# One more seven-product group in the last block of each MLP quarter, with the quarters written out

## The edit

In block 3 of every quarter three groups, at the places 2, 4 and 6, are fast, where two were, at 2 and 5. The pairs of `w_down` rows they use are 1, 3 and 7, so a third set of activation sums (`s_down_third`) is made in block 1. Where a fast group stands two places behind another, TensorE takes the product with `t4` fourth, not first (`sums_last`). VectorE and ScalarE follow another order in block 3, `t_of(0, 4)` stands one step later, and all loops over quarters are written out, with waits on constants.

```diff
-K_ORDER = ((0, 1, 2, 4, 3, 5, 6, 7),) * 3 + ((0, 1, 3, 2, 4, 7, 5, 6),)
-FAST_AT = ((4, 7), (4, 7), (4, 7), (2, 5))
-FAST_K = (3, 7)
+ORDER_4_7, ORDER_2_4_6 = (0, 1, 2, 4, 3, 5, 6, 7), (0, 2, 1, 4, 3, 5, 7, 6)
+QUARTER = ((ORDER_4_7, (4, 7)),) * 3 + ((ORDER_2_4_6, (2, 4, 6)),)
+UP_K, DOWN_K = (3, 7), (1, 3, 7)
+SCRATCH = 2048
...
+        s_down_third = sb("s_down_third", [P, 2, 4, P], F32R)
...
 # ScalarE, block 1 and block 3
                 right(1, 3)
+                s_hi(len(UP_K) + len(DOWN_K) * q, s_downs[0])
                 act_hi(1, 1)
...
                 fast(3, 2)
                 upper(3, 3)
-                upper(3, 4)
-                t_hi_of(3, 5)
-                fast(3, 5)
-                upper(3, 6)
+                fast(3, 4)
+                t_hi_of(3, 4)
+                upper(3, 5)
+                fast(3, 6)
+                t_hi_of(3, 6)
+                upper(3, 7)
                 p1_copy((q, 3, FF_BLOCKS * q + 3))
-                upper(3, 7)
-
-            quarter(0, 0)
-            with act.Fori(0, QUARTERS - 1) as i:
-                quarter(1, i)
+
+            for q in range(QUARTERS):
+                quarter(q)
...
 # VectorE, block 0, block 1 and block 3
-                t_of(0, 4)
                 lower(0, 1)
                 if q:
                     down_result(q - 1, 3, 0)
                     down_result(q - 1, 3, 1)
+                t_of(0, 4)
                 lower(0, 2)
...
                     act_lo(blk, 0)
+                    if blk == 1:
+                        s_sums(len(UP_K) + len(DOWN_K) * q)
                     lower(blk, 3)
+                    if blk == 1:
+                        s_lo(len(UP_K) + len(DOWN_K) * q, s_downs[0])
                     act_lo(blk, 1)
...
                 fast(3, 2)
-                x_to_sums(FF_BLOCKS * q + 2, 0, base=by_b)
                 lower(3, 3)
+                t_of(3, 4)
+                x_to_sums(FF_BLOCKS * q + 2, 0)
+                fast(3, 4)
+                t_lo_of(3, 4)
+                lower(3, 5)
                 down_result(q, 2, 0)
+                t_of(3, 6)
                 down_result(q, 2, 1)
-                lower(3, 4)
-                t_of(3, 5)
-                t_lo_of(3, 5)
-                fast(3, 5)
-                lower(3, 6)
+                fast(3, 6)
+                t_lo_of(3, 6)
                 lower(3, 7)
...
 # TensorE, fast_group
-                pe.wait_ge(t_lo_ready, fast_index(q, blk, at) + 1)
-                product(C21, a22, t4)
+                sums_last = at - 2 in fast_at(q, blk)
+                if not sums_last:
+                    pe.wait_ge(t_lo_ready, fast_index(q, blk, at) + 1)
+                    product(C21, a22, t4)
                 pe.wait_ge(lo_ready, n + 2)
                 product(C12, s4, b22).then_inc(fast_made, 1)
                 product(C11, a12, b21).then_inc(fast_made, 1)
...
                 product(P1, a11, b11).then_inc(fast_made, 1)
+                if sums_last:
+                    pe.wait_ge(t_lo_ready, fast_index(q, blk, at) + 1)
+                    product(C21, a22, t4)
                 product(P6, s2, t2).then_inc(fast_made, 1)
```

More of the change, by code:

```diff
@@ L141, in taken_at, with k_order, fast_at @@
     return 18 + b if b < 2 else end(b) + 3
-K_ORDER = ((0, 1, 2, 4, 3, 5, 6, 7),) * 3 + ((0, 1, 3, 2, 4, 7, 5, 6),)
-FAST_AT = ((4, 7), (4, 7), (4, 7), (2, 5))
-FAST_K = (3, 7)
-FASTS = sum(len(at) for at in FAST_AT)
+ORDER_4_7, ORDER_2_4_6 = (0, 1, 2, 4, 3, 5, 6, 7), (0, 2, 1, 4, 3, 5, 7, 6)
+QUARTER = ((ORDER_4_7, (4, 7)),) * 3 + ((ORDER_2_4_6, (2, 4, 6)),)
+UP_K, DOWN_K = (3, 7), (1, 3, 7)
+SCRATCH = 2048
+def k_order(q, blk):
+    return QUARTER[blk][0]
+def fast_at(q, blk):
+    return QUARTER[blk][1]
 GROUPS = KT // PK
@@ L199, in is_fast @@
         return False
-    _, blk, at, _ = ff_place(n)
-    return at in FAST_AT[blk]
+    q, blk, at, _ = ff_place(n)
+    return at in fast_at(q, blk)
 def plain(n):
@@ L209, in fast_index @@
 def fast_index(q, blk, at):
-    return FASTS * q + sum(len(f) for f in FAST_AT[:blk]) + FAST_AT[blk].index(at)
+    before = [divmod(b, FF_BLOCKS) for b in range(FF_BLOCKS * q + blk)]
+    return sum(len(fast_at(*b)) for b in before) + fast_at(q, blk).index(at)
 def last_fast(q, blk):
-    return fast_index(q, blk, FAST_AT[blk][-1])
+    return fast_index(q, blk, fast_at(q, blk)[-1])
 def freed_by(n):
@@ L373, in build @@
         gt_raw = [gt_raw_a[:], gt_raw_b[:]]
+        s_up = [s_up_two[:, :, u] for u in range(len(UP_K))]
+        s_downs = [s_down_two[:, :, 0], s_down_third[:], s_down_two[:, :, 1]]
         wf_raw, b_f = col[:, R_WF:R_BF], col[:, R_BF:R_ALL]
@@ L497, in _, with load @@
         def _(sp):
[L498 to L503, removed]
+            def load(n, src):
+                if n >= RING:
                     sp.wait_ge(lo_ready, n - RING + 1)
@@ L574, in load_ff @@
                     else:
-                        sp.wait_ge(lo_ready, base + (freed_by(n) + 1))
+                        sp.wait_ge(lo_ready, freed_by(n) + 1)
                     sp.dma_start(raw_f[:].rearrange("p (k s) n -> p k (s n)", k=PK), src).then_inc(fast_landed, 16)
                     return
-                sp.wait_ge(lo_ready, base + (freed_by(n) + 1))
+                sp.wait_ge(lo_ready, freed_by(n) + 1)
                 slot = plain(n) % RING
                 sp.dma_start(raw[slot], src).then_inc(landed[slot], 16)
[L582 to L594, removed]
+            for quarter in range(QUARTERS):
+                for n in load_order(quarter):
+                    q, blk, at, side = ff_place(n)
+                    pair = k_order(q, blk)[at]
+                    k = slice(PK * pair, PK * (pair + 1))
                     c = WIDE * (blk % UPS) + COLS * side
@@ L599, in _ @@
                     if blk < UPS:
-                        src = w_up[:, k, bass.ds(i * D + (D + c), width)]
+                        load_ff(n, w_up[:, k, D * q + c:D * q + c + width])
                     else:
-                        src = w_down_rows[:, bass.ds(i * KT + (KT + k.start), PK), c:c + width]
-                    load_ff(n, src, base=i * FF_PIECES)
+                        load_ff(n, w_down[q, :, k, c:c + width])
             for c in range(NBD - 1):
@@ L639, in _, with split, empty @@
         def _(act):
-            def split(n, base=0, base16=0):
+            def split(n):
                 slot = plain(n) % RING
-                act.wait_ge(landed[slot], base16 + 16 * (plain(n) // RING + 1))
+                act.wait_ge(landed[slot], 16 * (plain(n) // RING + 1))
                 if n >= RING:
-                    act.wait_ge(piece_used, base + (n - RING + 1))
+                    act.wait_ge(piece_used, n - RING + 1)
                 act.activation(whi[n % RING], raw[slot], ACT.Copy).then_inc(hi_ready, 1)
-            def empty(b, outs, scale, func=ACT.Copy, base=0):
-                act.wait_ge(piece_used, base + (max(end(b) + 1, KT)))
+            def empty(b, outs, scale, func=ACT.Copy):
+                act.wait_ge(piece_used, max(end(b) + 1, KT))
                 for tok in range(TOK):
@@ L876, in _, with plain_hi @@
                 gate_upper(7, jb)
-            def plain_hi(g, k, dst, base=0, bk=None):
-                act.wait_ge(tr_made, base + (g + 1))
+            def plain_hi(g, k, dst, bk=None):
+                act.wait_ge(tr_made, g + 1)
                 act.activation(dst[:, 0, k:k + PK, :],
@@ L892, in a_copy, with s_hi, t_upper, fast_upper @@
                 last.then_inc(a_copied, 1)
[L894 to L898, removed]
+            def s_hi(i, dst):
+                act.wait_ge(s_made, 4 * (i + 1))
+                act.activation(dst[:, 0], s_raw[:], ACT.Copy).then_inc(s_hi_ready, 1)
+            def t_upper(f, n_before):
                 if n_before is not None:
-                    act.wait_ge(piece_used, base_n + (n_before + 1))
+                    act.wait_ge(piece_used, n_before + 1)
                 for h in range(2):
-                    act.wait_ge(t_made, base * 3 + (3 * f + 1 + 2 * h))
+                    act.wait_ge(t_made, 3 * f + 1 + 2 * h)
                     act.activation(t_hi[:, 2 * h:2 * h + 2, :], t_raw[:, 2 * h:2 * h + 2, :],
                                    ACT.Copy).then_inc(t_hi_ready, 1)
-            def fast_upper(n, f, base=0, base_f=0):
-                act.wait_ge(fast_landed, base_f * 16 + 16 * (f + 1))
-                act.wait_ge(piece_used, base + (n + 2 - RING))
+            def fast_upper(n, f):
+                act.wait_ge(fast_landed, 16 * (f + 1))
+                act.wait_ge(piece_used, n + 2 - RING)
                 r = n % RING
@@ L930, in wo_events @@
                             g, pair = G_X2 + 2 * j + a, 2 * j + a
-                            if pair in FAST_K:
+                            if pair in UP_K:
                                 act.wait_ge(tr_made, g + 1)
-                                if FAST_K.index(pair):
```

(151 more changed lines are left out.)

70 lines of the change are left out of this document (33 added, 37 removed).

## The program it belongs to

```python
def reference(x, mem, ..., w_out, norm2_g, w_up, w_down):
    ...
        x = x + merged @ w_out          # x is (1, 256, 2048), float32

        h2 = _rms(x, norm2_g)
        x = x + jnp.square(jax.nn.relu(h2 @ w_up)) @ w_down   # w_up (2048, 8192), w_down (8192, 2048)
    return x
```

## Where the time went without the edit

| | |
|---|---|
| time, median of 3 (lowest to highest) | 1624.13 us (1623.04 to 1625.54) |
| span of the profiled execution | 1621.0 us |
| TensorE matmul busy | 1614.0 us (100%) x7406 |
| VectorE busy | 1182.3 us (73%) |
| ScalarE busy | 872.5 us (54%) |
| DMA queue of the loads | 61.6% of 16 engines |
| chain that ended last | PE 94%, DMA 2%, DVE 1%, ACT 1%, issue 1% |
| `wlo` of one plain piece (L1120) | 1225 ns mean, x490 |
| `t_lo` of one fast group (L1546) | 2288 ns mean, x32 |

### Profiler output for the unedited kernel

One profiled execution on the slowest core, in us unless ns is written; L12 is line 12 of the kernel. 1 busy time (PEld: TensorE's weight loads), 2 busy tenths in 40 slices (PEclk: granted clock), 3 DMA queues, 4 the chain that ended last, 5 costly groups with the idle time before them and its releaser, 6 DMA issues.

```text
span 1621.0 us, 19990 instructions
## 1 busy us (share of the span) xinstructions
PE 1614.0 (100%) x7406; PEld 1341.8 (83%) x7406; DVE 1182.3 (73%) x1301; ACT 872.5 (54%) x1025; POOL 4.8 (0%) x13
## 2 busy tenths in 40 slices
PE   9999999999999999999999999999999999999998
PEld 8888888888888888888888888888888888888887
DVE  5877767555477777766665678887788787887877
ACT  6855444443455555544345566655665466556663
POOL 0000000000000000000000000000000000000000
PEclk9999999999999999999999999999999999999999
DMA  9766565555665666676556656566565656666654
GB/s 327 278 189 186 165 194 156 157 169 163 176 180 183 206 196 191 192 265 197 185 189 191 208 186 194 179 209 197 191 198 183 212 179 196 202 202 192 192 189 149
DMA packets 150134, 315.91 MB, mean 195 GB/s; under 512 B 9120, under 2 KB 9760, under 8 KB 149280
## 3 DMA queue, kind: packets, MB, share of 16 engines
q1 hardware_dynamic: 150048, 314.72, 61.6%
HBM read 312.59 MB, written 2.10 MB: 194 GB/s over the span
## 4 chain that ended last, share of the span: by engine, by line
PE 94%; DMA 2%; DVE 1%; ACT 1%; issue 1%; SPq 0%; DVEq 0%; ACTq 0%
PE bank L1996 42%; PE bank L1809 36%; PE bank L2099 9%; PE bank L2017 3%; DMA raw<-in_w_mem_kv 2%; PE bank L1828 2%; DVE wlo L1120 1%; ACT whi L647 1%; PE bank L1843 1%; PE bank L1948 0%; PE bank L1870 0%; PE bank L1910 0%; PE bank L1969 0%; DVE sm L1181 0%; DVE junk L1180 0%
## 5 line engine op out<-in xcount | busy, mean ns | idle before, releaser
L1120 DVE TENSOR_TENSOR wlo<-raw,whi 128x1024 fp32r<-128x1024 f32 x490 | 594.6, 1225 | 323.4 <-ACT whi L647 319.8
L647 ACT ACTIVATE whi<-raw 128x1024 fp32r<-128x1024 f32 x490 | 515.0, 1058 | 518.2 <-PE bank L1809 252.0
L1809 PE MATMUL bank<-whi,lhs_a 128*128 128x512 f32 x1280 | 397.3, 392 | 0.0
L1996 PE MATMUL bank<-whi,lhs_a 128*128 128x512 f32 x1248 | 385.3, 390 | 0.0
L1809 PEld LDWEIGHTS bank<-whi,lhs_a 128*128 128x128 f32 x1280 | 238.0, 188 | 47.7
L1996 PEld LDWEIGHTS bank<-whi,lhs_a 128*128 128x128 f32 x1248 | 233.8, 188 | 48.2
L1809 PE MATMUL bank<-wlo,lhs_a 128*128 128x512 f32 x640 | 249.5, 390 | 0.0
L1996 PE MATMUL bank<-wlo,lhs_a 128*128 128x512 f32 x624 | 243.1, 390 | 0.0
L1996 PE MATMUL bank<-whi,lhs_b 128*128 128x512 f32 x768 | 237.5, 391 | 0.0
L1996 PEld LDWEIGHTS bank<-whi,lhs_b 128*128 128x128 f32 x768 | 143.6, 188 | 29.4
L1996 PE MATMUL bank<-wlo,lhs_b 128*128 128x512 f32 x384 | 149.6, 390 | 0.0
(11 more groups left out here) (257 smaller groups left out, 1629.3 us busy)
## 6 DMA issues: line engine op xcount, KB each, us to landing
raw<-in_w_in SPq DMA_DIRECT2D x208, 512.0 KB, 3.8
raw<-in_w_up SPq DMA_DIRECT2D x96, 512.0 KB, 3.8
raw<-in_w_down SPq DMA_DIRECT2D x96, 512.0 KB, 4.5
raw<-in_w_out SPq DMA_DIRECT2D x32, 512.0 KB, 4.2
raw_f<-in_w_up SPq DMA_DIRECT2D x16, 1024.0 KB, 4.9
raw_f<-in_w_down SPq DMA_DIRECT2D x16, 1024.0 KB, 5.0
raw<-in_w_mem_kv SPq DMA_DIRECT2D x30, 512.0 KB, 6.3
raw<-in_w_conv_out SPq DMA_DIRECT2D x16, 512.0 KB, 4.6
```

The source lines that it names most:

```text
L647: act.activation(whi[n % RING], raw[slot], ACT.Copy).then_inc(hi_ready, 1)
L1120: dve.tensor_tensor(wlo[n % RING], raw[plain(n) % RING], whi[n % RING].bitcast(F32), ALU.subtract).then_inc(lo_ready, 1)
L1809: last = pe.matmul(dst, lhs[:, part, k + kk, s], w[:, kk, :], start=(k + kk == 0 and i == 0), stop=(k + kk == tiles - 1 and i == 2))
L1996: last = pe.matmul(bank[2 * side + tok], lhs[:, part, PK * k + kk, P * tok:P * (tok + 1)], w[:, kk, :], start=(at + kk == 0 and i == 0), s ...
```

## Measured

Slower: a run takes 0.73% more time than it did.

The change takes 1635.18 us (median of 5, 1632.95 to 1636.33), the kernel before 1623.06 us beside it: a ratio of 1.0073, 95% interval 1.0062 to 1.0084. It is slower by 12 us, in the direction of the forecast, and above the range. The profiled execution is one of 1632.95 us; its span is 1631.2 us, 10.2 us more than that of before.

The account below looks back on a forecast made before the run. TensorE was taken to bound the MLP, busy for the whole span. New waits of 7.2 us less 2.7 us of matmuls saved gave a rise of 4.5 us, to 1628.6 us, in 1621 to 1634.

Parts of the forecast that it names:

- The saving: MLP, block 3: three matmuls fewer in each quarter, 0.227 us each, 0.68 us a quarter, 2.7 us in all.
- The loops: Loops over the quarters written out: gives nothing, since TensorE did not wait for them.
- The third set of activation sums: Block 1: the added sums should fit into VectorE's idle time; no cost counted.
- The waits in block 3: Places 4 and 6: TensorE waits some 0.9 us at each for low parts, 7.2 us over four quarters.
- The step that failed: Total: block 3 waits of 7.2 us less 2.7 us, a rise of 4.5 us; no term for the next quarter's block 0.

## Review

### Why the prediction had the direction right and the size wrong

The measured outcome, 12 us slower, has one cause in two places: TensorE was at its limit in the whole MLP (before, none of its 512-column matmuls there starts more than 0.1 us late), and the change put VectorE's work in an order in which two operations that nobody hurries for, `x_to_sums` and the two results, stand ahead of sums that the next weights hang on. That cost about 7 us of waiting in block 3 and near 5 us at the start of the next quarter. With only these two orders changed back or mended the kernel took 1623.10 us, where the change takes 1635.18 us and the kernel before, beside it, 1623.62.

**The saving.** The prediction counted 12 matmuls of 0.227 us, 2.7 us. The count is right (7406 to 7394 matmuls), and a quarter free of the new waits was up to 0.5 us shorter than before, of 0.68 us due (with both orders mended, 171.8 us from TensorE's transposes in block 1 of one quarter, at 1324.61 us, to those of the next, at 1496.39, against 172.3 us before).

**The loops.** Said to be worth nothing, and so it was: with the loops alone written out the kernel took 1623.01 us, 0.9997 of before.

**The third set of activation sums.** Said to fit into VectorE's idle time in block 1. It nearly did: in the blocks 1 and 2 of the change TensorE has one gap, of 0.26 us, 0.4 with the late start behind it, in the first quarter. It waits there for a low part that VectorE makes right behind these sums; no run takes the sums away to show that they are the cause.

**The waits in block 3.** The prediction derived two waits of 0.9 us for each quarter, 7.2 us: the second load of the landing buffer takes 4.9 us, the sums follow, and `x_to_sums` with 2.35 us stands between them and the low parts that TensorE wants. The mechanism held; that the total came out so near is in part luck. The trace of the change has eight gaps of 0.50 to 1.00 us, 5.0 us in all, a mean of 0.63 and not 0.9; matmuls right behind a wait and at the late product with `t4` start late as well and add about 0.25 us to each wait, a term that the prediction did not have, so 7 us. With `x_to_sums` moved ahead of the sums, and nothing else, seven of the eight waits were gone and the kernel took 1627.26 us.

**The step that failed: the sum ended at block 3.** The prediction put at nothing, without a word, the line of the diff that moves `t_of(0, 4)`, the weight sums of the fast group at place 4, behind the two results in the next quarter's block 0. VectorE does the same work either way. But ScalarE takes its instructions in order, and its program has `t_hi` of place 4 ahead of the high parts of place 2; `t_hi` can't start before those sums. In the change it waited 5.27 us there, the two pieces of place 2 stood behind it, and TensorE stood 1.28 us, 1.4 with the late start behind it, at place 2 in three quarters: 4.2 us, and with some 0.7 us in quarter 0 near 5 us. With `t_of` alone put back the kernel took 1629.06 us, 5.8 over the kernel before, where the sum without this term gave 4.5; with VectorE's order left as in the change and ScalarE's `t_hi` moved behind those two pieces it took 1629.42 us. The second shows that ScalarE's order, not VectorE's load, carried the delay. In the kernel before with its loops written out, moving `t_of(0, 4)` alone cost 3 us (1626.36 us in place of 1623.01), without a third fast group.

The Trainium skill, "TensorE: Matmul & The Clock Gate", section on the array's architectural detail, says that ScalarE and VectorE take their queues strictly first in, first out. The trace agrees for ScalarE: 5.27 us idle in front of `t_hi`, and then four high parts in 3.88 us with no wait between them.

**What remains.** -2.7, +7 and +5 make 9 to 10 us, which is the 10.2 us between the two profiled spans; at the end VectorE's last additions come some 0.7 us later after the last matmul (from its start to the end 1625.49 to 1631.2 us, against 1616.02 to 1621.0 us). With both orders mended that end and the gaps left, some 2.5 us, are why the 2.7 us saved still did not come through. The median of the change lies another 2 us above its profiled execution, and the change's runs spread over 3.4 us. Where those 2 us are, no trace shows; that the new waits hang on the landing of a load, which varies, would fit, but was not tested.

### What to carry to other kernels

When the diff moves an instruction, ask not only whether its own engine has the time, but which instruction on another engine waits for it, and what stands in line behind that one. In a kernel at one engine's limit a helper's total of idle time (VectorE has 26% here) does not show what a change costs; what counts is the chain from a buffer that is freed to the operand that is wanted, and work that nobody is waiting for belongs into the holes of that chain, such as the flight time of a load. A saving of 0.17% is as large as a wait of 0.7 us in each quarter, so it needs every such place to be free.

### What was not expected of the hardware

A short wait of TensorE costs more than the waits view shows. Its matmuls start every 0.227 us and are shown as 0.39 us long, so a gap of 1.28 us reads as 1.12; and behind the first matmul after it another 0.12 us is lost (0.57 us for two matmuls in place of 0.45). The Trainium skill, "Perfetto Trace Analysis", section on the tensor engine's instruction, says that the end shown for a matmul is an estimate and not observed. No run here shows where a matmul truly ends; the trace shows 0.39 us for each and 0.227 us from start to start. For the change the two lines of the waits view on the MLP come to 7.1 us, the gaps between starts to 8.8 us, and the late starts behind them add some 2.5 us more.
